# Fused decoder layer on 8 cores: half of the FFN gate and up weights kept in bfloat16 in DRAM after their first cast, and the third group's first tile loaded into the halo's row

## The diff under test

While slots 1 and 4 run, each of the first 11 gate and up chunks (the first half), once landed and cast in `gus`, is also stored to an internal DRAM tensor `keep` in bfloat16, by the SyncE queue. Slots 3 and 5, which use the same weights, fetch these 11 chunks from `keep` with no cast, 512 KB read in place of 1 MB; chunks 11 to 21 are fetched as before. A load that reuses a buffer whose content is being kept waits for the store too. Besides, tile 0 of the third group no longer goes through staging: it is loaded during slot 2 straight into the `xres` row that the halo had, and the second load of that tile falls away. The other five tiles go through staging, their preparation one unit earlier than before, and their loads into `xres` are issued every third unit in place of every second.

```diff
+KEEP_FROM = (1, 4)
+KEPT_IN = (3, 5)
...
             if s == STAGED:
-                at[s, j] = D1[s - 1] + (1, 4, 5, 7, 9, 10)[i]
+                at[s, j] = D1[s - 1] + (0, 2, 4, 6, 8, 9)[i]
...
+    keep_d = nc.dram_tensor("keep", [2, HC, P, 2048], BF16, kind="Internal").ap()
...
+    def kept_count(s, c):
+
+        q = NFC * s + c
+        return sum((NFC * t + k) % 3 == q % 3 and NFC * t + k <= q for t in KEEP_FROM for k in range(HC))
...
     def x_row(s, j):
-        if s == STAGED:
-            return staging[j % 3]
+        if s == STAGED and j > 0:
+            return staging[(j - 1) % 3]
         return xres[:, tile_no(s, j) % NX, :]
...
         def load_gu(q):
             if q >= 3:
                 e.wait_ge(S["pe_u"], 2 * (q - 2))
             s, c = divmod(q, NFC)
-            e.dma_start(out=gus[q % 3][:, :], in_=wgu_d[SLOTS[s][0]][c, :, :]).then_inc(S[f"d_gu{q % 3}"], 16)
+            if q >= 3:
+                s3, c3 = divmod(q - 3, NFC)
+                if s3 in KEEP_FROM and c3 < HC:
+                    e.wait_ge(S[f"d_keep{q % 3}"], 16 * kept_count(s3, c3))
+            if s in KEPT_IN and c < HC:
+                k = KEPT_IN.index(s)
+                qk = (NFC * KEEP_FROM[k] + c) % 3
+                e.wait_ge(S[f"d_keep{qk}"], 16 * kept_count(KEEP_FROM[k], c))
+                e.dma_start(out=gus[q % 3][:, :], in_=keep_d[k, c, :, :]).then_inc(S[f"d_gu{q % 3}"], 16)
+            else:
+                e.dma_start(out=gus[q % 3][:, :], in_=wgu_d[SLOTS[s][0]][c, :, :]).then_inc(S[f"d_gu{q % 3}"], 16)
...
         def load_staged(j):
-            if j == 0:
+            if j == 1:
                 e.wait_ge(S["v_gv"], 2 * GT - 1)
                 e.wait_ge(S["v_u"], 2 * GT - 1)
-            elif j == 1:
+            elif j == 2:
                 e.wait_ge(S["pe_pv"], 2 * (2 * GT - 1))
...
+        def keep_gu(s, c):
+
+            q = NFC * s + c
+            e.wait_ge(S[f"d_gu{q % 3}"], 16 * (q // 3 + 1))
+            e.dma_start(out=keep_d[KEEP_FROM.index(s), c, :, :], in_=gus[q % 3][:, :]).then_inc(S[f"d_keep{q % 3}"], 16)
...
         for u in range(NU + TAIL):
+            if u < NU and UNITS[u][0] == "gu" and UNITS[u][1] in KEEP_FROM and UNITS[u][2] < HC and UNITS[u][3] == 0:
+                keep_gu(UNITS[u][1], UNITS[u][2])
...
-            for j in range(GT):
+            if u == FIRST[2] + 20:
+                load_x(NX)
+            for j in range(1, GT):
                 if u == PREP_AT[STAGED, j] - 5:
                     load_staged(j)
...
-            if FIRST[STAGED] + 6 <= u < FIRST[STAGED] + 18 and (u - FIRST[STAGED]) % 2 == 0:
-                load_x(NX + (u - FIRST[STAGED] - 6) // 2)
+            if FIRST[STAGED] + 6 <= u < FIRST[STAGED] + 21 and (u - FIRST[STAGED]) % 3 == 0:
+                load_x(NX + 1 + (u - FIRST[STAGED] - 6) // 3)
```

More of the change, by code:

```diff
@@ L200 @@
     "d_c0 d_c1 d_gfin d_ck d_cv d_scr d_ld d_gu0 d_gu1 d_gu2 d_wd0 d_wd1 d_win d_wout d_rope0 d_rope1 d_st0 d_st1 d_st2 "
-    "d_okv d_okv2 d_og d_oc v_ident v_setup a_esink pe_bs a_bsamp pe_ws v_wsamp v_ckb a_vaugc pe_ktc a_ktc "
+    "d_keep0 d_keep1 d_keep2 d_okv d_okv2 d_og d_oc v_ident v_setup a_esink pe_bs a_bsamp pe_ws v_wsamp v_ckb a_vaugc pe_ktc a_ktc "
     "a_sq v_msp p_rp v_xsp pe_nt v_hT v_msf p_rf v_fin "
@@ L640, in prep_sum @@
             f, g = SLOTS[s]
-            if s == STAGED:
-                e.wait_ge(S[f"d_st{j % 3}"], 16 * (j // 3 + 1))
+            if s == STAGED and j > 0:
+                e.wait_ge(S[f"d_st{(j - 1) % 3}"], 16 * ((j - 1) // 3 + 1))
+            elif s == STAGED:
+                e.wait_ge(d_x[0], 32)
             elif f == 0:
@@ L1273, in load_staged @@
         def load_staged(j):
-            if j == 0:
+            if j == 1:
                 e.wait_ge(S["v_gv"], 2 * GT - 1)
                 e.wait_ge(S["v_u"], 2 * GT - 1)
-            elif j == 1:
+            elif j == 2:
                 e.wait_ge(S["pe_pv"], 2 * (2 * GT - 1))
-            elif j == 2:
+            elif j == 3:
                 e.wait_ge(S["v_yg2"], 2 * GT - 1)
@@ L1284, in load_staged @@
                 e.wait_ge(S["v_xsp"], PREP_NO[STAGED, j - 3] + 1)
-            e.dma_start(out=staging[j % 3], in_=xin[tile_no(STAGED, j), :, :]).then_inc(S[f"d_st{j % 3}"], 16)
+            k = (j - 1) % 3
+            e.dma_start(out=staging[k], in_=xin[tile_no(STAGED, j), :, :]).then_inc(S[f"d_st{k}"], 16)
+        def keep_gu(s, c):
+            q = NFC * s + c
+            e.wait_ge(S[f"d_gu{q % 3}"], 16 * (q // 3 + 1))
+            e.dma_start(out=keep_d[KEEP_FROM.index(s), c, :, :], in_=gus[q % 3][:, :]).then_inc(S[f"d_keep{q % 3}"], 16)
         def store_y(s, j):
```

## The program it belongs to

```python
def _ffn_half(x, g, wg, wu, wd):
    h = _rmsnorm(x, g)
    return x + 0.5 * ((jax.nn.silu(h @ wg) * (h @ wu)) @ wd)
...
hp = _ffn_half(hp, norm_ffn1[l], ffn1_gate[l], ffn1_up[l], ffn1_down[l])
q, k, v, u, gv = _in_proj(_rmsnorm(hp, norm_mix[l]), w_in[l], gmlp_v_norm[l])
ya = _swa_prompt(q, k, v, attn_sinks[l])       # window 128, rotary, sinks
yg = _gmlp(u, gv, ws, gmlp_b_s[l])             # chunks of 128
hp = hp + _out_proj(ya, yg, norm_attn_out[l], norm_gmlp_out[l], w_out[l])
hp = _ffn_half(hp, norm_ffn2[l], ffn2_gate[l], ffn2_up[l], ffn2_down[l])
y_prompt = _rmsnorm(hp, norm_final)
```

## The kernel as it stood

| | |
|---|---|
| Time, median of 3 runs | 1315.36 us (lowest 1313.54) |
| Profiled execution | 1315.11 us; its span 1313.6 us on core 6, the slowest (cores 1305.0 to 1313.6) |
| TensorE (PE) matmuls busy | 1243.4 us, 95% of the span |
| VectorE (DVE), ScalarE (ACT), GpSimd (POOL) busy | 712.4, 339.9, 291.4 us |
| Gate and up matmuls (L368) | 686.2 us busy; 33.4 us of idle time just before them, 22.6 of it ended by the DMA that fills `gus` |
| Down-projection matmuls (L387) | 345.5 us busy, 0.0 idle before |
| Chain that ended last | PE 83%, DMA 8%, DVE 4%, issue 4% |
| HBM read and written | 240.20 MB and 13.12 MB |

### Profiler output for the unedited kernel

The page is one execution under the profiler, slowest core; times in us unless marked ns, Lnnn a source line. Parts: engine busy times, 40 slices in busy tenths (PEclk is TensorE's granted clock), DMA queues, the critical chain, the costliest instruction groups (busy, mean ns, idle before and its releaser), DMA issues.

```text
span 1313.6 us, 24093 instructions; the slowest of 8 cores (1305.0 to 1313.6 us)
## 1 busy us (share of the span) xinstructions
PE 1243.4 (95%) x8221; PEld 710.5 (54%) x8221; DVE 712.4 (54%) x1327; ACT 339.9 (26%) x707; POOL 291.4 (22%) x433
## 2 busy tenths in 40 slices
PE   3899999999999999999997899999999999989997
PEld 1454555654555466556644546556545555555663
DVE  3342346566666556666665334556666765733444
ACT  2120130242333133333331101303323332310112
POOL 1110122232332123333222101113323311311102
PEclk9999999999999999999999999999999998999998
DMA  7797994961354355225579856645632562694652
GB/s 176 147 165 174 186 167 86 165 103 32 62 91 76 66 93 93 51 47 90 103 156 205 172 84 108 114 68 97 109 66 44 100 141 47 134 165 80 112 90 96
DMA packets 47181, 143.26 MB, mean 109 GB/s; under 512 B 5752, under 2 KB 8696, under 8 KB 46776
## 3 DMA queue, kind: packets, MB, share of 16 engines
q0 software_dynamic: 35136, 109.59, 51.4%
q1 hardware_dynamic: 11928, 32.14, 7.8%
HBM read 240.20 MB, written 13.12 MB: 193 GB/s over the span
## 4 chain that ended last, share of the span: by engine, by line
PE 83%; DMA 8%; DVE 4%; issue 4%; ACT 1%; DVEq 0%; POOL 0%; SPq 0%; ACTq 0%; POOLq 0%
PE ps L368 42%; PE ps L387 24%; PE ps L410 7%; DMA gus<-wgu 7%; PE ps L554 4%; PE ps L355 1%; DMA xres<-xin 1%; ACT junk L635 1%; PE ps L462 1%; PE ps L544 1%; PE ps L404 1%; DVE th L876 1%; DVE ropeAR L929 1%; DVE hT L853 0%; PE ps L507 0%
## 5 line engine op out<-in xcount | busy, mean ns | idle before, releaser
L368 PE MATMUL ps<-hT,gus 128*128 128x384 bf16 (+1 forms) x4224 | 686.2, 321 | 33.4 <-DMA gus<-wgu 22.6
L368 PEld LDWEIGHTS ps<-hT,gus 128*128 128x128 bf16 x4224 | 411.7, 99 | 285.8 <-issue 57.3
L387 PE MATMUL ps<-wds,hid 128*128 128x512 bf16 (+1 forms) x1540 | 345.5, 379 | 0.0
L664 ACT ACTIVATE th<-ps 128x384 f32<-128x384 f32 (+1 forms) x264 | 124.9, 473 | 609.3 <-PE ps L368 605.5
L876 DVE SCALAR_TENSOR_TENSOR th<-th,ps 128x384 f32<-128x384 f32 (+1 forms) x264 | 140.1, 531 | 260.0 <-ACT th L664 259.8
L387 PEld LDWEIGHTS ps<-wds,hid 128*128 128x128 bf16 (+1 forms) x1540 | 148.6, 98 | 171.1 <-issue 4.2
L1178 POOL DMA_DIRECT2D gus<-wgu x132 | 73.8, 559 | 494.9 <-PE ps L368 483.8
L894 DVE SCALAR_TENSOR_TENSOR xres<-ps,xres 128x512 f32<-128x512 f32 x140 | 96.6, 690 | 159.0 <-PE ps L387 158.9
L880 DVE TENSOR_TENSOR hid<-ps,th 128x384 bf16<-128x384 f32 (+1 forms) x264 | 141.5, 536 | 44.5 <-PE ps L368 30.5
L1189 POOL TENSOR_TENSOR stat<-stat,mhalf 128x1 f32<-128x1 f32 x121 | 81.4, 677 | 360.8 <-DVE stat L832 360.4
L410 PE MATMUL ps<-wreg,hTm 128*128 128x512 bf16 (+1 forms) x552 | 115.0, 351 | 3.1 <-DVE ropeAR L935 3.0
(11 more groups left out here) (102 smaller groups left out, 591.0 us busy)
## 6 DMA issues: line engine op xcount, KB each, us to landing
gus<-wgu POOLq DMA_DIRECT2D x132, 512.0 KB, 7.0
wds<-wd POOLq DMA_DIRECT2D x72, 384.0 KB, 8.0
xres<-xin SPq DMA_DIRECT2D x18, 512.0 KB, 12.3
yout<-xres SPq DMA_DIRECT2D x17, 512.0 KB, 4.5
wds<-wd POOLq DMA_DIRECT2D x24, 256.0 KB, 8.2
wreg<-win POOLq DMA_DIRECT2D x8, 448.0 KB, 11.8
wreg<-wout POOLq DMA_DIRECT2D x8, 256.0 KB, 10.3
scr<-wreg SPq DMA_DIRECT2D x1, 1544.0 KB, 6.2
```

The source lines that it names most:

```text
L368: i = e.matmul(ps[:, b, 0:w], lhsT=gus[q % 3][:, half + kc * 128: half + (kc + 1) * 128], rhs=hT[:, kc, st:st + w], start=(kc == 0), stop= ...
L387: i = e.matmul(ps[0:cols, b, :], lhsT=hid[:, c, j * P:j * P + cols], rhs=wds[m][:, c, :], start=(c == 0), stop=(c == HC - 1))
L664: e.activation(out=th[n % 2][:, 0:w], in_=ps[:, RING_NO["g", n] % 3, 0:w], func=AF.Tanh, scale=0.5).then_inc(S["a_th"], 1)
```

## On the chip

The kernel now needs 0.82% less time.

The kernel after the change took 1302.27 us in the median of its runs, beside 1313.95 us for the kernel before in the same comparison. The ratio is 0.9918, 95% interval 0.9901 to 0.9934: 0.8% less, some 11 us. (The medians are over all runs; the ratios leave out executions in which the cores of one die ran at a lower clock.)

The account below looks back on a forecast made before the run. The prediction took TensorE to bound the kernel, its matmuls busy for 95% of the span. From 1315 us it subtracted 13 for waits and 2 for the clock and added 3 for the stores: 1303 us, range 1296 to 1312.

Parts of the forecast that it names:

- Only TensorE's gaps and the clock around them can be won: Whole kernel: TensorE's matmuls are busy for 95% of the span, so only its gaps and the clock lost there remain.
- A kept chunk takes 1.6 in place of 3.4 us of all DMA engines: Slots 3 and 5: a kept 512 KB chunk takes about 1.6 us of all engines, not 3.4; some 20 us less each.
- The `gus` waits of both slots: Slots 3 and 5: TensorE's waits for gate and up weights, 8.1 and 4.2 us, were expected to go nearly whole.
- Most of the 2.8 us wait for the last tile's `hT` goes: Slot 5 as the prediction words it: most of 2.8 us goes, as the last staged tile is prepared a unit earlier.
- The clock returns 2 us: Clock of 0.89 over 39.9 us of matmuls costs up to 4.4 us; perhaps 2 return if the waits cause it.
- The stores cost 3 us in slot 1 and nothing in slot 4: Slot 1: 11 stores make some loads late, 3 us taken back; slot 4: mixing stretches the chunks, nothing counted.
- The way to no gain: Both storing slots: loads 1 to 2 us late in most of first six chunks, clock falls: 1317 us; no separate chance.

## Looking back

### Why the prediction was right

The forecast was 1303 us, within 1296 to 1312; the kernel took 1302.27, 0.9918 of before (interval 0.9901 to 0.9934). The main cause of the gain is the kept loads. A gate and up chunk that is fetched in bfloat16 needs about half the DMA time of one that is cast from float32: a packet that lands 4096 bytes took 159 ns in place of 324, and where the DMA engines are full, kept loads land 344 to 434 GB/s and cast loads mostly 184 to 223. With the stores still made but all chunks cast as before, the kernel took 1317.86 us (ratio 1.0028); fetching from the kept copy alone makes the step from there to 1302.27 (0.9918).

Point by point. A slot is the pass of one FFN over one third of the tokens; slots 1 and 4 make the stores, slots 3 and 5 fetch the kept copies, `gus` are the three buffers for gate and up weights, and `hT` is the normalised input of a tile. Lengths and waits by slot are means of the 8 cores.

- **Only TensorE's gaps and the clock around them can be won: right.** Slot 3 shortened by 9.7 us, 6.5 of it idle time and the rest at a clock that rose from 0.978 to 0.992. Slot 5 shortened by 4.8 us, 3.9 of it idle time. Matmuls were busy for 1240.6 us before and 1237.6 after in the mean of the cores (1243.4 on the slowest core of each); the 3 us come from slot 3, where it fell from 170.3 to 167.1 as the clock rose. When the reloads of the third group's rows were held back and the last waits of slot 3 shrank to 0.3 us, its clock rose to 1.000. In one and the same stretch of the execution, 712 to 760 us, the slowest core had a clock of 0.89 before and 0.93 after, and 1.00 with the reloads held back. The page "TensorE: Matmul & The Clock Gate" of the Trainium skill, section "HAM oscillation", describes a kernel in which waits for a DMA between batches of matmuls bring the clock down. By that rule, the trace agrees in slot 3. Not every such wait did so: with the stores alone, slot 1 had 1.9 us of `gus` waits and a clock of 1.000.
- **A kept chunk takes 1.6 in place of 3.4 us of all DMA engines, 20 us less in each of two slots: right in kind, the saving too large.** In the first 65 us of slot 5 the casting queue kept the engines busy for 49.4 us before and 34.7 after, that is 15 less. The rates behind the forecast, 9.7 and 20.6 GB/s an engine, were read in a stretch where two queues share the engines, and include what their packets wait for each other there. At 324 and 159 ns for 4096 bytes the rates are 12.6 and 25.8 GB/s, and 8 packets an engine for each of 11 chunks make 14.5 us of difference.
- **The `gus` waits of both slots "go nearly whole": this step missed for one of them.** In slot 5 they fell from 4.1 to 0.1 us. In slot 3 they fell only from 6.7 to 3.5; the forecast had read 9.1 us on the slowest core before, and the slowest core after still had 4.3. The one wait that stayed there ends a load of 13.0 us, issued at 705.74 us, among five loads of the third group's rows. The change spaces these out by three units of TensorE's work in place of two, but SyncE, which issues them, is held by semaphores and not by those units: they left close together both before (five of six within 4 us) and after (four of five within 2 to 4 us), as soon as the output stores ahead of them were issued. With each made to wait for a later chunk, the `gus` waits of slot 3 fell to 0.3 us and the kernel took 1298.85 us, ratio 0.9887. That is the part of the forecast gain which the change left behind. The kept loads, which another queue issues, then took 6.0 us in place of 6.9 in the median of this stretch. The page "DMA: Bandwidth & Descriptors" of the Trainium skill, section "Issuing engines are not separate DMA queues", says that the DMAs of all issuing engines interleave on the same 16 DMA engines. By that rule, the trace agrees: later loads on SyncE's queue made those of GpSimd's arrive sooner.
- **Most of the 2.8 us wait for the last tile's `hT` goes: right, but only because the loads got faster too.** With the earlier preparation and the halo's row alone, that wait also vanished, yet the `gus` waits of slot 3 grew from 6.7 to 8.4 us, the slot shortened by 2.1 us, and the whole kernel by nothing measurable (0.9988, interval 0.9957 to 1.0020). With the keeping alone slot 3 shortened by 5.1 us and the kernel took 1308.25 us (0.9963). The two together give 9.7, more than the 7.2 of the parts.
- **The clock returns 2 us: undersized.** What is not idle time is about 3 us in slot 3 and 1 us in slot 5.
- **The stores cost 3 us in slot 1 and nothing in slot 4: right.** Slot 1 went from 241.6 to 244.8 us, with 2.2 us of `gus` waits where there were 0.1; without any keeping it was 241.5, and with the stores alone 243.9. Slot 4 is 0.7 us longer, and 0.5 of that was there without any keeping.
- **The way to no gain, loads late by 1 to 2 us in most of the first six chunks of both storing slots and a lower clock behind them, did not come.** The slowest core had one `gus` wait of 2.0 us in slot 1 and none in slot 4, and the clock of the two slots was 0.997 and 0.988, against 1.000 and 0.988 before.

That 1303 lay within 1 us of the measured time is in part luck. The over- and undersized terms cancelled: waits gave 10 us in place of 13, the clock 4 in place of 2, and slots 1, 2 and 4 took 4.4 in place of 3. Besides, the sum started from 1315 us, where the kernel before took 1313.95 in the comparison.

Still open: no run has told apart the cast and the bytes of its source. The packet times speak for the bytes, as float32 rows loaded with no cast take 159 to 172 ns for 4096 bytes read, and a cast packet that reads 8192 takes 324. Nor were the tile in the halo's row and the earlier preparation tried one without the other. The run with the stores alone was about 5 us slower than that with neither stores nor kept loads, by their ratios, and slots 1 and 4 of the profiled executions show 3 of them.

### What to carry to other kernels

Where weights are cast by the DMA and used more than once, look at the DMA engines' share in the stretches in which TensorE waits for them. Here it was 0.90, and a copy stored once as cast paid, as the stores fell into slots in which loads had time to spare (some 3 us lost there, 14 to 15 won in the slots with kept loads), even though the total HBM traffic stayed the same. Remove the waits of a stretch together, as one that is taken away alone can come back at the next load that is late. And an issue placed at a later unit of the program moves nothing if its engine waits for nothing there: check in the trace when it leaves, and give it a semaphore to wait on.

### What the runs showed of the hardware

- Loads that a DMA casts from float32 to bfloat16 landed bytes at half the rate of uncast ones: a packet that lands 4096 bytes took 324 ns in the median when cast and 159 ns when fetched as bfloat16. Counted by the bytes read the two are alike, 25.3 and 25.8 GB/s an engine, and so are float32 rows loaded with no cast (159 to 172 ns for 4096 bytes).
- A 512 KB load issued amid a burst of another queue took 13.0 us where the median of its kind is 4.6. The burst's own loads took 18.1 us, and 5.5 when they were issued some 16 us later and 4.8 us apart. The burst delayed loads on the other queue as well as its own.
